# Expert stage: gated and split expert output, single-pass way back between gather halves, first pair gathered in routing

**Profiler page.** One profiled execution on the slowest core, in us unless ns is written; L12 is line 12 of the kernel. 1 busy time (PEld: TensorE's weight loads), 2 busy tenths in 40 slices (PEclk: granted clock), 3 DMA queues, 4 the chain that ended last, 5 costly groups with the idle time before them and its releaser, 6 DMA issues. The chain is left out here.

```text
span 2254.5 us, 33241 instructions
## 1 busy us (share of the span) xinstructions
PE 2130.4 (94%) x13753; PEld 1468.4 (65%) x13753; DVE 1124.7 (50%) x1759; ACT 770.8 (34%) x1029; POOL 3.0 (0%) x6
## 2 busy tenths in 40 slices
PE   6978889999999999999997999999999999999999
PEld 4757634443333333334434888998888888998888
DVE  4764512111111111112215876788865874788874
ACT  3553221111001100111114554546544653546543
POOL 0000000000000000000000000000000000000000
PEclk8989989999999999999998999999999999999999
DMA  9443779999999999999996655444655665434652
GB/s 373 163 172 123 303 307 429 430 430 430 430 430 430 430 429 430 430 430 430 430 428 199 194 193 181 150 131 132 206 198 176 195 196 188 143 121 149 195 198 75
DMA packets 200254, 626.02 MB, mean 278 GB/s; under 512 B 13200, under 2 KB 150224, under 8 KB 164304
## 3 DMA queue, kind: packets, MB, share of 16 engines
q1 hardware_dynamic: 197536, 622.72, 71.6%
q10 hardware_dynamic: 2608, 1.72, 0.3%
HBM read 623.36 MB, written 1.05 MB: 277 GB/s over the span
## 5 line engine op out<-in xcount | busy, mean ns | idle before, releaser
L2070 DVE TENSOR_TENSOR w_low<-ring,w_high 128x2048 fp32r<-128x2048 f32 x168 | 384.0, 2290 | 170.0 <-ACT w_high L2065 170.0
L2065 ACT ACTIVATE w_high<-ring 128x2048 fp32r<-128x2048 f32 x168 | 320.3, 1910 | 175.1 <-PE bank L2409 139.4
L2404 PE MATMUL bank<-h_both,w_high 128*128 128x512 f32 x1344 | 322.5, 392 | 0.0
L2404 PEld LDWEIGHTS bank<-h_both,w_high 128*128 128x128 f32 x1344 | 246.6, 188 | 48.9
L1828 PE MATMUL bank<-ring,ut 128*64 128x512 f32 x1024 | 243.2, 624 | 31.7 <-DMA ring<-in_exp_w_dram 31.6
L1800 PE MATMUL bank<-ring_odd,xt 128*64 128x512 f32 x1024 | 224.7, 596 | 0.9 <-DMA ring_odd<-in_exp_w_dram 0.9
L1800 PE MATMUL bank<-ring,xt 128*64 128x512 f32 x1024 | 223.3, 594 | 0.3 <-ACT xt L1882 0.3
L1886 ACT ACTIVATE sg<-glu 128x512 f32<-128x512 f32 x32 | 20.2, 630 | 545.4 <-DVE glu L1949 545.4
L1828 PEld LDWEIGHTS bank<-ring,ut 128*64 128x64 f32 x1024 | 71.6, 142 | 187.3 <-issue 127.3
L1965 DVE SCALAR_TENSOR_TENSOR xT<-bank,mod,xT 128x256 f32<-128x256 f32 x128 | 55.6, 480 | 248.5 <-PE bank L1842 248.5
L2409 PEld LDWEIGHTS bank<-h_both,w_low 128*128 128x128 f32 x1344 | 167.6, 188 | 7.0
(11 more groups left out here) (552 smaller groups left out, 2658.8 us busy)
## 6 DMA issues: line engine op xcount, KB each, us to landing
ring<-in_exp_w_dram SPq DMA_DIRECT2D x64, 2048.0 KB, 26.7
ring_odd<-in_exp_w_dram SPq DMA_DIRECT2D x64, 2048.0 KB, 27.9
ring<-in_exp_w_dram SPq DMA_DIRECT2D x128, 1024.0 KB, 25.1
ring<-in_ffn_w_gate_dram SPq DMA_DIRECT2D x44, 1024.0 KB, 5.5
ring<-in_ffn_w_up_dram SPq DMA_DIRECT2D x44, 1024.0 KB, 5.4
ring<-in_ffn_w_down_dram SPq DMA_DIRECT2D x44, 1024.0 KB, 4.9
ring<-in_w_in_dram SPq DMA_DIRECT2D x36, 1024.0 KB, 5.5
ring<-in_ada_w_dram SPq DMA_DIRECT2D x24, 1024.0 KB, 12.1
```

The source lines that it names most:

```text
L2065: nc.scalar.activation(w_bufs[0][u % BUFS], ring2[:, u % RING2, :], ACT.Copy).then_inc(high2, 1)
L2070: nc.vector.tensor_tensor(w_bufs[1][u % BUFS], ring2[:, u % RING2, :], w_bufs[0][u % BUFS].bitcast(F32), ALU.subtract).then_inc(low2, 1)
L2404: return nc.tensor.matmul(b[:, :], w_parts[0][:, at:at + P], moving.rearrange("p a t -> p (a t)"), start=start, stop=False, skip_group_che ...
```

**Old kernel.**

| | us |
|---|---|
| time, median of 3 (2255.13 to 2259.84) | 2257.37 |
| the profiled execution: its time | 2256.3 |
| its span | 2254.5 |
| PE busy in the span | 2130.4 (94%) |
| DVE busy | 1124.7 (50%) |
| ACT busy | 770.8 (34%) |
| the way back of one pair, eight float32 matmuls 128x256 (L1842), from 837.91 | 4.10 |
| L2409, PE, single-pass matmuls 128x256 of a later stage, x1344 | 169.1 |
| first expert instruction, from the start of the span | 288.03 |
| last weights product of the experts starts | 1189.81 |

**Task.**

```python
def moe_ffn(h, router_w, router_b, w1, b1, w2, b2):     # h [256, 1024]
    logits = h @ router_w + router_b                    # 32 experts
    top_val, top_idx = top_k(logits, 4)
    gates = softmax(top_val)
    # for each expert e, the tokens that chose it (slots):
    #   u = clamped_swiglu(h[slot_tokens] @ w1[e] + b1[e])     w1[e] 1024 x 2048
    #   y[slot_tokens] += gate[slot] * (u @ w2[e] + b2[e])     w2[e] 1024 x 1024
    ...

def clamped_swiglu(hh):
    x_glu = minimum(hh[..., ::2], 7.0)
    x_lin = clip(hh[..., 1::2], -7.0, 7.0)
    return x_glu * sigmoid(1.702 * x_glu) * (x_lin + 1.0)
```

**Modification.**

- `y` is multiplied by the gate of its slot as it is copied out of PSUM (`y_high`, ScalarE), and the rounding rest goes to `y_low` (VectorE). The way back multiplies both with a 0/1 matrix (`chosen_rows`) in single passes, in four parts: two ahead of the gather's first half, one between the halves, one behind.
- The gates by slot are transposed with both orders of the pair (four transposes for two), and VectorE takes them, as a comparison and a sum.
- The first pair is picked and gathered in the routing stage, into `first_xt`; in the middle of a pass the first pair of the next pass is gathered there too.
- In routing, five of the eight scalings of `xT` move from ScalarE to VectorE, and an Exp on one column is issued earlier.
- Odd experts' rows stand in the other half of the partitions.

```diff
-        ring_odd = sb("ring_odd", [P, 8, SLOT], where=moe, align=1024)
+        pick_gate = sb("pick_gate", [P, TT, 3, SLOTS], where=moe)
         b_parts = sb("b_parts", [P, F_E + D // 2], F32R, where=moe)
-        passes = sb("passes", [P, 1], I32, where=moe)
+        pick = sb("pick", [P, TT, 2, SLOTS], where=moe)
+        xt = sb("xt", [P, DC, 2 * SLOTS], where=moe)
+
+        def pick_pair(i):
+
+            for e2 in range(2):
+                for a in range(TT):
+                    ins = nc.vector.tensor_scalar(pick[:, a, e2, :], const("slot"), rank[:, a, bass.ds(i * 2 + e2, 1)], None, ALU.is_equal)
+            return ins
+
+        def gather_half(n, b):
+
+            for j in range(4):
+                c = 4 * n + j
+                for a in range(TT):
+                    ins = nc.tensor.matmul(b[:, P * j:P * j + P], h_nat[:, a, T * (c // 2) + c % 2:T * (c // 2) + T:2],
+                                           pick[:, a, :, :].rearrange("p e s -> p (e s)"), start=(a == 0), stop=(a == TT - 1))
+            return ins
+
+        def take_half_x(n, b, xt):
+            return nc.scalar.activation(xt[:, 4 * n:4 * n + 4, :].rearrange("p c s -> p (c s)"), b[:, :], ACT.Copy)
...
+                pe.wait_ge(sem("h_turned_taken"), 4)
+                pe.wait_ge(sem("first_picked"), 1)
+                for n in range(2):
+                    gather_half(n, bank[2 + n]).then_inc(sem("first_xt_ready"), 1)
...
+                nc.scalar.activation(table_first[:, :], ones[:, 0:1], ACT.Exp)
                 act.wait_ge(sem("groups_ready"), 1)
                 nc.scalar.activation(groups[:, :], bank[4][:, 0:T], ACT.Copy).then_inc(sem("groups_taken"), 1)
                 for n in range(4):
                     act.wait_ge(sem("h_turned"), n + 1)
                     nc.scalar.activation(h_nat[:, n // 2, 512 * (n % 2):512 * (n % 2) + 512], bank[n % 2][:, :], ACT.Copy).then_inc(sem("h_turned_taken"), 1)
-                act.wait_ge(sem("x_gain_ready"), 1)
-                for c in range(4):
-                    nc.scalar.activation(xT[:, c, :], xT[:, c, :], ACT.Identity, bias=x_gain[:, 1, c:c + 1], scale=x_gain[:, 0, c:c + 1])
                 act.wait_ge(sem("shifted_logits"), 1)
                 nc.scalar.activation(work[:, :, :], work[:, :, :], ACT.Exp).then_inc(sem("exp_ready"), 1)
-                for c in range(4, DC):
+                act.wait_ge(sem("x_gain_ready"), 1)
+                for c in range(X_ON_DVE, DC):
                     nc.scalar.activation(xT[:, c, :], xT[:, c, :], ACT.Identity, bias=x_gain[:, 1, c:c + 1], scale=x_gain[:, 0, c:c + 1])
+                for n in range(2):
+                    act.wait_ge(sem("first_xt_ready"), n + 1)
+                    take_half_x(n, bank[2 + n], first_xt)
...
+                dve.wait_ge(sem("x_gain_ready"), 1)
+                for c in range(X_ON_DVE):
+                    dve.wait_ge(sem("h_ready"), c + 1)
+                    nc.vector.tensor_scalar(xT[:, c, :], xT[:, c, :], x_gain[:, 0, c:c + 1], x_gain[:, 1, c:c + 1], ALU.mult, ALU.add)
...
+                st.tell(pick_pair(0), "first_picked")
...
+        MIDDLE = PAIRS // 2
+        BACK = (0, 1, 3, 2)
...
                     def turn_gates(i):
                         pe.wait_ge(sem("gates_picked"), i + 1)
-                        for a in range(TT):
-                            ins = nc.tensor.transpose(bank[7][:, P * a:P * a + P], pick_gate[:, a, :, :].rearrange("p e s -> p (e s)"), ident)
+                        for dh in range(2):
+                            for a in range(TT):
+                                ins = nc.tensor.transpose(bank[7][:, T * dh + P * a:T * dh + P * a + P],
+                                                          pick_gate[:, a, dh:dh + 2, :].rearrange("p e s -> p (e s)"), ident)
                         ins.then_inc(sem("gates_turned"), 1)
...
                         if not isinstance(e, int) or e:
-                            pe.wait_ge(sem("y_taken"), e * 2)
+                            pe.wait_ge(sem("y_low"), e * 2)
...
-                    def back(i):
-                        pe.wait_ge(sem("y_taken"), i * 4 + 4)
-                        pe.wait_ge(sem("gate_slots_ready"), i + 1)
-                        for n in range(4):
-                            if n >= 2:
-                                pe.wait_ge(sem("acc_added"), i * 4 + (n - 1))
-                            else:
-                                pe.wait_ge(sem("ut_ready"), i * 2 + 2)
-                            for j in range(2):
-                                m = 2 * n + j
-                                ins = nc.tensor.matmul(bank[6 + n % 2][:, T * j:T * j + T], y[:, P * m:P * m + P], gate_slots[:, :], start=True, stop=True)
-                            ins.then_inc(sem("back"), 1)
-
-                    def body(i, first=False):
-                        up(i * 2 - 1, 1, i - 1)
+                    def back(i, k, b):
+                        n = BACK[k]
+                        if k == 0:
+                            pe.wait_ge(sem("y_low"), i * 4 + 4)
+                        for j in range(2):
+                            m = 2 * n + j
+                            for part, y in enumerate((y_high, y_low)):
+                                ins = nc.tensor.matmul(b[:, T * j:T * j + T], y[:, P * m:P * m + P], chosen_rows[:, n // 2, :],
+                                                       start=(part == 0), stop=(part == 1), skip_group_check=True)
+                        ins.then_inc(sem("back"), 1)
+
+                    def body(i, first=False, after_next=False):
+                        up(i * 2 - 1, 1, i - 1, first_xt if first else xt)
+                        pe.wait_ge(sem("picked"), i)
                         if not first:
                             pe.wait_ge(sem("ut_ready"), i * 2 - 1)
-                            back(i - 2)
-                        gather(i)
+                            back(i - 2, 0, bank[6])
+                            back(i - 2, 1, bank[7])
+                        if after_next:
+                            pe.wait_ge(sem("next_xt_taken"), 2)
+                        gather(0)
+                        if not first:
+                            pe.wait_ge(sem("acc_added"), i * 4 - 6)
+                            back(i - 2, 2, bank[7])
+                        gather(1)
+                        if not first:
+                            pe.wait_ge(sem("acc_added"), i * 4 - 7)
+                            back(i - 2, 3, bank[6])
+                            pe.wait_ge(sem("acc_added"), i * 4 - 5)
+                        turn_gates(i - 1)
                         down(i * 2 - 2, 0)
                         if not first:
                             pe.wait_ge(sem("acc_added"), i * 4 - 4)
                         turn_units(i * 2 - 1)
-                        turn_gates(i - 1)
                         up(i * 2, 0, i)
                         down(i * 2 - 1, 1)
                         pe.wait_ge(sem("ut_ready"), i * 2)
                         turn_units(i * 2)
 
-                    gather(0)
-                    up(0, 0, 0)
+                    up(0, 0, 0, first_xt)
                     turn_units(0)
                     body(1, first=True)
-                    with pe.Fori(2, PAIRS) as i:
+                    with pe.Fori(2, MIDDLE) as i:
+                        body(i)
+                    gather_next()
+                    body(MIDDLE, after_next=True)
+                    with pe.Fori(MIDDLE + 1, PAIRS) as i:
                         body(i)
                     up(E - 1, 1, LAST)
                     pe.wait_ge(sem("ut_ready"), E - 1)
-                    back(LAST - 1)
+                    for k, b in enumerate((6, 7, 4, 5)):
+                        back(LAST - 1, k, bank[b])
+                    pe.wait_ge(sem("acc_added"), 4 * (LAST - 1) + 2)
+                    turn_gates(LAST)
                     down(E - 2, 0)
+                    pe.wait_ge(sem("acc_added"), 4 * (LAST - 1) + 1)
+                    turn_units(E - 1)
+                    down(E - 1, 1)
                     pe.wait_ge(sem("acc_added"), 4 * LAST)
-                    turn_units(E - 1)
-                    turn_gates(LAST)
-                    down(E - 1, 1)
-                    back(LAST)
+                    for k, b in enumerate((6, 7, 4, 5)):
+                        back(LAST, k, bank[b])
...
-                    def take_gates(i):
-                        act.wait_ge(sem("gates_turned"), i + 1)
-                        nc.scalar.activation(gate_slots[:, :], bank[7][:, 0:T], ACT.Copy).then_inc(sem("gate_slots_ready"), 1)
-
-                    def take_y(e, side):
+                    def take_y(e, side, i):
+                        act.wait_ge(sem("slot_gates"), i + 1)
                         act.wait_ge(used_down, p * (4 * E) + (e * 4 + 4))
                         for dh in range(2):
```

(138 more changed lines are left out.)

6 lines of the change are left out of this document (2 added, 4 removed).

**After the run.** The edit cost 1.1% of the run time.

| | us |
|---|---|
| before, median of 4 (2255.13 to 2259.84) | 2257.74 |
| after, median of 4 (2279.30 to 2282.74) | 2280.43 |
| ratio, 95% interval | 1.0106 (1.0093 to 1.0119) |
| the profiled execution after, its span | 2277.5 |

The change made the kernel slower by 22.7 us, 1.1%. These lines of the page after answer to those shown of before: busy tenths, granted clock in tenths, DMA share in tenths and GB/s, in 40 slices of the span.

The account below looks back on a forecast made before the run. The prediction took the expert stage as bound by its weight stream at 430 GB/s; an earlier start (-4.3), late losses (+5.2) and the tail (-1.7) summed to -0.8 us, called no change: 2256.5 us, range 2251 to 2266.

Parts of the forecast that it names:

- An earlier start: Start of the expert stage: first up product at about 291 instead of 295.17, some 4.3 us earlier, moving the whole stage.
- A release of TensorE about 2 us later per expert: Ahead of each next up product: bias choice queues behind two y_low operations on VectorE; a pair loses 4.0 us.
- The way back from 4.10 to about 2.0 us: Per pair of experts: 16 passes shorten the way back; with about 0.3 for more turned gates, a pair gains 1.8.
- The two at the end of the stage: The two ways back in the tail of the expert stage, forecast to return about 1.7 us.
- Steady pairs absorb this in waits for DMA: Steady expert pairs: TensorE busy 54.96 of 58.20 us, so waits for DMA were to hide the pair's loss.
- the last six experts: Late stretch, busy 58.09 of 58.20 us: 12 us of stalls less 5.4 gains less 1.4 small waits, 5.2 us lost.
- the sum: Whole kernel: -4.3 + 5.2 - 1.7 = -0.8 us, called no change, 2256.5 us.
- The clock drop: Strongest way to slower: each 2 us stall lowers TensorE's granted clock, 1.7 us; six unabsorbed give about 2267 us.

**Why the prediction was wrong.**

The change cost 22.7 us because the choice of an expert's bias, which TensorE needs for its next product, was placed on VectorE behind two operations that wait for ScalarE. TensorE idles 2.1 us per expert, a drop of the granted clock to its lower level behind about one of two such waits takes 1.7 us more, and this makes TensorE the limit of the whole stage in place of the weight stream. With the choice put first again and all the rest of the change kept, the kernel took 2256.1 us, against 2256.4 before; with such waits alone put into the kernel before it took 2313.5 us, more than the change, as there the drop came behind both waits of most pairs. The prediction had this wait, held that waits for DMA would absorb it, and judged the kernel unchanged at 2256.5 us, range 2251 to 2266; it took 2280.4.

- **An earlier start, 4.3 us. Right in mechanism, too large for what it brings.** From the rank to the first product 14.00 us became 9.84, so 4.2 us less. But it isn't what the kernel gains: with the choice first, the first bias starts 5.4 us earlier in the profiled executions, the last one 1.6 us, and the time differs by less than 0.1% from before. It was wrong to carry the start to the end in full: 2.4 us go in that kernel's first product, which runs in part at the lower clock (16.39 us against 13.95). Where the rest goes was not tested.
- **A release of TensorE about 2 us later per expert. Right.** 2.09 and 2.12 us of idle were measured, 64.1 us in all. What a pair loses by it was forecast at 4.0 us and came to 4.1 at full clock (56.17 us with the wait filled with matmuls that nothing uses, 52.04 with the choice first).
- **The way back from 4.10 to about 2.0 us. Right for the passes, too large for what they bring.** Its sixteen single passes follow each other at 0.12 us. With the more costly turn of the gates a pair gained 1.4 us (52.04 against 53.40) where 1.8 were forecast. The two at the end of the stage returned about 0.5 where 1.7 were forecast: from the last expert's bias to the next stage's first matmul it took 46.5 us before and 46.0 with the choice first. In the changed kernel it is 46.7, with 1.7 us of a slowed product in it. TensorE now waits there for y_low, 1.84 and 2.51 us, where it waited 1.04 and 1.30 for ScalarE before.
- **"Steady pairs absorb this in waits for DMA" was the step that failed.** It needs a TensorE period clearly below the 58.5 us a pair of the weight stream, which alone set the pace in the middle of the stage before. Without a drop of the clock a pair with the late choice would take 56.2 us, and so it was when the wait was filled with matmuls that nothing uses: expert 9 (of 0 to 31) started 4.1 us late, expert 25 was 0.6 us early, and in the end only the last six experts lost, 7.5 us where 5.2 were forecast; that kernel took 2262.5 us. In the changed kernel the drop makes it 57.92 us, only 0.6 below the stream. So what is lost ahead of expert 9 (13.1 us, from 2.9 early to 10.2 late) stays lost: the middle pairs give 4.8 us back in eight pairs, and the gather for the next pass takes 4.4 again. The last six experts lose 12.8 us, three drops among them. 13.1 - 0.4 + 12.8 - 2.9 gives the 22.6 us by which expert 31 is late.
- **The first experts were left out of the sum.** Before the change they too ran without waits for DMA, at 53.4 us a pair, on weights that were already in SBUF (up to 400 us TensorE never waited for DMA, and between 531 and 999 it did for 26.9 us); one stretch of the middle and one of the end were taken for the whole stage. A period above 53.4 us is paid at both ends of the stage, and the first end is recovered in the middle only as far as it stays below 58.5.
- **The clock drop was named as the way to slower, at 1.7 us each. Right in size, wrong in weight.** It was priced for six experts, 10 us, to 2267 us. It comes in nearly every pair, and its worst effect is not its own length but that it takes away the slack: with the waits filled, so that the clock stayed at 1.00, the kernel was 17.9 us faster. The Trainium skill, "TensorE: Matmul & The Clock Gate", section "HAM oscillation — how this bites in real kernels", describes a kernel in which TensorE waits some 3 to 5 us for data ahead of each tile, and each tile then starts at the lower clock. The waits here are shorter, 2.1 us; this trace shows such a drop behind nearly all of the odd experts' waits, 15.65 us against 13.95, and not behind the even ones' from expert 4 on.

The gather for the next pass, which this single pass doesn't use, accounts for 5.4 of the 22.7 us; without it the changed kernel took 2275.0 us. By the traces 4.3 us of this is its own work and the rest mostly one drop of the clock fewer. It costs that only while TensorE is the limit: with the choice first, which keeps this gather, the kernel is as fast as before.

**What to carry to other kernels.**

An operation that releases the bottleneck engine goes ahead of all that merely has to be done by then: two pairs of lines in another order were worth 24 us here (2280.4 against 2256.1). Slack to a stream is not a number per iteration: walk through the stage and ask at which iterations the engine is held by the stream, for what it loses elsewhere is recovered only there, and only at the rate of the difference of the two periods. A short wait on TensorE is to be priced with the clock drop that may follow it, and where the two periods are close, that price decides which of them is the limit.

**What the runs showed of the hardware.**

- Waits of 1.9 to 2.2 us on TensorE, with dense matmuls ahead of and behind them, were often followed by the lower of the two clock levels (granted 0.50, 1.2 GHz) for about 3 us, at 1.7 us of loss; but not all: in the changed kernel behind those of the odd experts, without its gather for the next pass behind those of the odd experts at first and later, from expert 21 to 29, of the even ones, and in the kernel before with the wait put in behind both in most pairs (61.24 us a pair) and behind neither in some (57.8). Waits of 0.8 and 1.1 us left the clock at 1.00. What decides it is open.
- Eight matmuls of 128x512 in the wait, which nothing reads, kept the clock at 1.00 and made the kernel faster by 17.9 us. The Trainium skill, "TensorE: Matmul & The Clock Gate", section "Part 1: The HAM clock gate", says that activity is what releases the throttle; the trace agrees, with 13.95 us for each product behind a filled wait.
- On VectorE, four operations of one input from SBUF, 128x512 in float32, took 1.43 us, and four with two inputs 2.50 us.
